# Moving the copies of the sample caches from the projection stage to the feed-forward loop of a two-layer decoder step

## The chip, the cores and the metric

The kernel runs on one core of a Trainium2 chip. The metric is the device time of one launch in microseconds (us). The kernel before took 3464.93 us as the median of three runs (3464.47 to 3470.57). A core has five instruction engines: TensorE (PE, matmuls), VectorE (DVE), ScalarE (ACT), GpSimd (POOL) and SyncE (SP, here only an issuer of DMAs), each with its own instruction stream. They meet at semaphores. Sixteen DMA engines move the data that SP, POOL and ACT ask for.

## The reference, cut to what matters

Two layers of a decoder trunk run one step for a prompt group (1024 tokens) and a sample group (8 sequences of 4 tokens) with the same weights. The outputs hold, beside the new activations, the caches of the sample group moved on by four rows:

```python
for layer in range(DEPTH):
    qa, ka, va, qb, kb, vb = mix_inputs(xp, *pre, pos_p)        # norm, one projection, rotary
    oa = dilated_attention_prompt(qa, ka, va)
    ob, _ = banded_attention(qb, kb, vb, WIN_B - 1, sink)
    xp = mix_output_and_ffn(xp, oa, ob, *post)                  # norms, w_out, SwiGLU
    qa, ka, va, qb, kb, vb = mix_inputs(xs, *pre, pos_s)
    full_a = jnp.concatenate([cache_a[layer], jnp.stack([ka, va], axis=2)], axis=1)
    full_b = jnp.concatenate([cache_b[layer], jnp.stack([kb, vb], axis=2)], axis=1)
    ...                                                         # attention over full_a, full_b
    new_a_s.append(full_a[:, t_len:])                           # 2044 old rows and 4 new ones
    new_b_s.append(full_b[:, t_len:])                           # 124 old rows and 4 new ones
    xs = mix_output_and_ffn(xs, oa, ob, *post)
```

The old rows of `new_a_s` and `new_b_s` are inputs. They go from DRAM to DRAM: 8176 KB for each of 8 sequences and each of 2 layers from `cache_a`, and 124 KB each from `cache_b`.

## The kernel before

All 1056 tokens (1024 prompt tokens and 32 sample tokens) are kept transposed, features on partitions, in `xm`. Each engine has one program, a loop over the two layers, and a layer has four stages. `meet` is a barrier of all engines, three per layer: after the projection and prompt attention, after the sample attention, and at the end of the layer.

**Projection and prompt attention.** A loop over four pairs of heads. In a pair PE projects four units of weights (K, Q, Q of the second mixer, V), then runs the prompt attention of both mixers. SP loads each unit into `w_raw` (`w_load`, L410, and L422), POOL splits it into a rounded part `w_hi` and a rest `w_lo` (`split_w`, L538 and L541), and PE multiplies with both (`product`, L375). After the four splits of a pair POOL issues four DMAs (L563, L566): the copies of two sequences of `cache_a` and `cache_b` to the outputs. POOL waits for them at the end of the layer only (`cache_out`). SP writes the pair's keys and values out (L430: `stage`, then `v_a`) and goes on to the weights of the next pair; after the last pair it loads masks and the caches of the first two sequences (`kv_load`, L445 to L449).

**Sample attention.** A loop over the 8 sequences.

**Output projection.** Eight units; POOL splits the weights (`split_o`, the same L538 and L541), PE multiplies, DVE adds to `xm` (`add_mixed`, L1098), ACT squares the sum for the next norm (`square_added`, L621).

**Feed-forward loop.** Eleven iterations f (`FI`), in each of which three tiles of weights of 1024 KB are loaded, j = 0, 1 (gate, up) and j = 2 (down). SP loads tile j into `f_raw[j % 2]` (L513, L517); ACT rounds it (`round_weights`, L769) to `f_hi[j]`; POOL writes the rest `f_lo[j]` (L587). SP issues tiles 0 and 1 of iteration f once POOL has split all three tiles of the iteration before (for f = 0: once it has split the last unit of the output projection), and tile 2 once tile 0 is split. PE waits at the head of an iteration for tiles 0 and 1 (`f_split`), does the six hidden pieces, waits for tile 2, and does the 24 down pieces. ACT's order around the first iteration is written out by hand:

```python
square_added(DC // 2 - 1, 0)
round_weights(0, 0)
square_added(DC // 2 - 1, 1)
norm_roots(l, 3)
round_weights(1, 0)
norm_hi(l, 3, hf2, g_hi)
```

In the loop ACT rounds tile 2 of f after the second hidden piece, and tiles 0 and 1 of f + 1 after the sixth.

Of the kernel before, what the change touches and what calls it, by code (L numbers as in the profile page):

```python
# [23 lines left out]
ds = bass.ds  # L24
# [7 lines left out]
NB, TS = 8, 4  # L32
# [7 lines left out]
LA, LB = 2048, 128  # L40
PAST = 4096
FF = 2816
FI = FF // (2 * P)
# [63 lines left out]
def trunk(nc, x_prompt, x_sample, cache_a, cache_b, attn_norm, w_in, q_norm_a, k_norm_a, q_norm_b,  # L107
# [5 lines left out]
    with ExitStack() as ctx:  # L113
# [176 lines left out]
        NGR = len(groups)  # L290
        groups_of = [[g for g in range(NGR) if groups[g][0] == s] for s in range(NST)]
        exps_to = [sum(1 + (m == "b") for m, _, _ in steps[:s + 1]) for s in range(NST)]
        NEXP = exps_to[-1]
        scores = Signal("scores", NP * NST)
# [10 lines left out]
        cache_out = Signal("cache_out", 16 * 2 * NB)  # L305
# [40 lines left out]
        def meet(eng, layer, k):  # L346

            eng.drain().then_inc(met, 1)
            eng.wait_ge(met, 5 + layer * 5 * MEETS + 5 * (k + 1))
            eng.sem_inc(waits_alone, 1)  # L350
# [179 lines left out]
        @block.gpsimd  # L530
        def _(pool):
            nc.gpsimd.memset(eps[:], EPS).then_inc(eps_set, 1)

            def split(l, k, raw_in, raw_count, hi_ready_, split_, raw, hi, lo):

                pool.wait_ge(raw_in.sem, raw_in.at(l, raw_count))
                pool.sem_inc(waits_alone, 1)
                nc.gpsimd.tensor_copy(hi, raw).then_inc(hi_ready_.sem, 1)  # L538
                pool.wait_ge(hi_ready_.sem, hi_ready_.at(l, k + 1))
                pool.sem_inc(waits_alone, 1)  # L540
                nc.gpsimd.tensor_tensor(lo, raw, hi.bitcast(F32), ALU.subtract).then_inc(split_.sem, 1)  # L541

            pool.drain().then_inc(met, 1)
            pool.wait_ge(met, 5)
            with pool.Fori(0, DEPTH) as l:
                for n, z in enumerate((q_rows_a[:], q_rows_b[:])):
                    nc.gpsimd.memset(z, 0.0).then_inc(zeroed.sem, 1)
                    pool.wait_ge(zeroed.sem, zeroed.at(l, n + 1))
                    pool.sem_inc(waits_alone, 1)

                def split_w(k, raw_count, slot):
                    split(l, k, w_raw_in, raw_count, w_hi_ready, w_split, w_raw[:], w_hi[:, slot], w_lo[:, slot])

                for u in range(2):
                    split_w(u, RAW[u], u)
                with pool.Fori(0, NP) as p:
                    for j in range(4):
                        pool.wait_ge(projected.sem, projected.at(l, 1 + 4 * p + j))
                        pool.sem_inc(waits_alone, 1)
                        split_w(2 + 4 * p + j, 32 + 80 * p + RAW_P[j], j % 2)  # L560
                    for b in range(2):

                        pool.dma_start(new_a_s[ds(l, 1), ds(2 * p + b, 1), 0:LA - TS].rearrange("l b t z h d -> (l b) (t z h d)"),  # L563
                                       cache_a[ds(l, 1), ds(2 * p + b, 1), TS:LA].rearrange("l b t z h d -> (l b) (t z h d)")
                                       ).then_inc(cache_out.sem, 16)
                        pool.dma_start(new_b_s[ds(l, 1), ds(2 * p + b, 1), 0:LB - TS].rearrange("l b t z h d -> (l b) (t z h d)"),  # L566
                                       cache_b[ds(l, 1), ds(2 * p + b, 1), TS:LB].rearrange("l b t z h d -> (l b) (t z h d)")
                                       ).then_inc(cache_out.sem, 16)
                meet(pool, l, 0)

                def split_o(i, dd):
                    split(l, 2 * dd + i, o_raw_in[i], 48 * (dd + 1), o_hi_ready, o_split,
                          f_raw[i][:, 0:D], f_hi[i][:, D:], f_lo[i][:, D:])

                split_o(0, 0)
                split_o(1, 0)
                meet(pool, l, 1)
                with pool.Fori(1, DC // 2) as dd:
                    for i in range(2):
                        pool.wait_ge(o_done[i].sem, o_done[i].at(l, dd))  # L580
                        pool.sem_inc(waits_alone, 1)
                        split_o(i, dd)
                with pool.Fori(0, FI) as f:
                    for j in range(3):
                        pool.wait_ge(f_hi_ready.sem, f_hi_ready.at(l, 3 * f + j + 1))
                        pool.sem_inc(waits_alone, 1)
                        nc.gpsimd.tensor_tensor(f_lo[j][:], f_raw[j % 2][:], f_hi[j][:].bitcast(F32), ALU.subtract  # L587
                                                ).then_inc(f_split.sem, 1)
                pool.wait_ge(cache_out.sem, cache_out.at(l, 16 * 2 * NB))
                pool.sem_inc(waits_alone, 1)  # L590
                meet(pool, l, 2)
# [3 lines left out]
        def _(act):  # L595
# [43 lines left out]
            with act.Fori(0, DEPTH) as l:  # L639
# [45 lines left out]
                with act.Fori(0, NP) as p:  # L685
# [22 lines left out]
                    def keep_probs(s):  # L708
                        for g in groups_of[s]:
                            _, a, b = groups[g]  # L710
                            if g >= 4:
                                act.wait_ge(mixed.sem, mixed.at(l, p * NDS + groups[g - 4][0] // 2 + 1))
                            act.wait_ge(p_turned.sem, p_turned.at(l, p * NGR + g + 1))
                            nc.scalar.activation(pt[:, g % 4, 0:(b - a) * P], ps[:, 4 + g % 2, 0:(b - a) * P],  # L714
                                                 ACT.Copy).then_inc(pt_ready.sem, 1)
# [426 lines left out]
        def _(pe):  # L1142
# [33 lines left out]
            with pe.Fori(0, DEPTH) as l:  # L1176
# [61 lines left out]
                with pe.Fori(0, NP) as p:  # L1238
# [40 lines left out]
                    def turn_probs(s):  # L1279
                        pe.wait_ge(probs.sem, probs.at(l, p * NST + s + 1))  # L1280
                        for g in groups_of[s]:
                            _, a, b = groups[g]
                            if g >= 2:
                                pe.wait_ge(pt_ready.sem, pt_ready.at(l, p * NGR + g - 1))
                            for c in range(a, b):
                                mm = pe.transpose(ps[:, 4 + g % 2, (c - a) * P:(c - a + 1) * P],  # L1286
                                                  p_buf[s % 4][:, c * P:(c + 1) * P], ident[:])
                            mm.then_inc(p_turned.sem, 1)
# [201 lines left out]
```

## Time and profile before

| | |
|---|---|
| median of three runs | 3464.93 us (3464.47 to 3470.57) |
| the profiled execution, its own time | 3459.93 us |
| its span, first to last instruction | 3458.4 us |
| mean granted TensorE clock | 0.930 of full speed |
| PE busy | 3126.1 us (90%) |
| POOL busy | 504.2 us (15%) |
| DMA, mean over the span | 96 GB/s |

The profile is one execution. Busy times are read engine by engine; what sets the time is read from the chain of work that ended last, which follows each instruction back to what released it. The layers begin at about 34 and 1740 us. In layer 0 the four pairs run from about 75 to 621 us, the sample attention to about 835, the output projection to 956, and the feed-forward loop from 971 to 1740. A line number is a line of the kernel. "Issue to landing" of a DMA is the time from the issuing instruction to the semaphore that tells of its end.

### The profile page before, as it was taken

The numbers are of one execution on the slowest core, as the hardware profiler recorded it, in microseconds if no ns is written. First come the engines' busy times: TensorE is split into PE (matmuls) and PEld (weight loads), VectorE is DVE, ScalarE is ACT, GpSimd is POOL, SyncE is SP. The second block draws the span as 40 slices with busy tenths as digits, with TensorE's granted clock in tenths as the row PEclk, the third lists the DMA queues.
The fourth block names the chain that finished last, engine by engine and source line by source line (L and its number), as shares of the span: only waits on it lengthen the run. The fifth ranks groups of instructions, "written<-read, shape, count | busy, mean of one in ns | idle before, by whom it ended". The sixth has DMA issues, their size and how long they took to land.

```text
span 3458.4 us, 52550 instructions
## 1 busy us (share of the span) xinstructions
PE 3126.1 (90%) x19146; PEld 2734.8 (79%) x19146; DVE 1365.4 (39%) x3140; ACT 866.9 (25%) x1714; POOL 504.2 (15%) x211
## 2 busy tenths in 40 slices
PE   5988888887989999999969889888878999999998
PEld 4867767434989999999967757753368999999998
DVE  5456456333333222222255465463244222322223
ACT  2244244212121212121123343351122212121210
POOL 1111110000211112121111101100002122211210
PEclk7989989888989999999989989989988999999999
DMA  4527429441211111111026256285321111111111
GB/s 148 177 72 228 155 87 279 140 138 47 86 37 49 36 61 40 45 36 61 12 83 222 86 162 222 86 248 154 110 75 49 37 61 36 49 36 61 37 48 50
DMA packets 181960, 332.61 MB, mean 96 GB/s; under 512 B 29808, under 2 KB 141744, under 8 KB 178992
## 3 DMA queue, kind: packets, MB, share of 16 engines
q1 hardware_dynamic: 170960, 194.43, 18.1%
q0 software_dynamic: 2816, 135.99, 11.8%
q8 instruction: 94, 1.54, 0.2%
q10 hardware_dynamic: 8032, 0.17, 0.1%
q14 instruction: 58, 0.48, 0.0%
HBM read 308.62 MB, written 157.94 MB: 135 GB/s over the span
## 4 chain that ended last, share of the span: by engine, by line
PE 80%; DVE 7%; issue 6%; ACT 5%; DMA 1%; DVEq 1%; ACTq 0%; SPq 0%
PE ps L375 61%; PE ps L1275 3%; PE ps L1300 2%; PE ps L1378 2%; PE ps L1352 2%; PE ps L1286 2%; PE ps L1380 2%; ACT pt L714 1%; PE ps L1195 1%; PE ps L1361 1%; ACT t_buf L701 1%; PE ps L1205 1%; DVE g_lo L852 1%; PE ps L1160 1%; DVE t_buf L837 1%
## 5 line engine op out<-in xcount | busy, mean ns | idle before, releaser
L375 PE MATMUL ps<-g_hi,f_hi 128*128 128x352 f32 x2496 | 815.5, 327 | 32.8 <-DVE g_lo L852 32.8
L375 PE MATMUL ps<-g_hi,f_lo 128*128 128x352 f32 x2496 | 811.2, 325 | 0.0
L375 PE MATMUL ps<-g_lo,f_hi 128*128 128x352 f32 x2496 | 809.7, 324 | 0.0
L375 PEld LDWEIGHTS ps<-g_hi,f_hi 128*128 128x128 f32 x2496 | 475.0, 190 | 38.4 <-DVE g_lo L852 38.2
L587 POOL TENSOR_TENSOR f_lo<-f_raw,f_hi 128x2048 fp32r<-128x2048 f32 x66 | 303.8, 4616 | 1212.0 <-ACT f_hi L769 1212.0
L375 PEld LDWEIGHTS ps<-g_hi,f_lo 128*128 128x128 f32 x2496 | 475.6, 191 | 0.0
L375 PEld LDWEIGHTS ps<-g_lo,f_hi 128*128 128x128 f32 x2496 | 475.6, 191 | 0.0
L1118 DVE TENSOR_TENSOR silu<-silu,ps 128x352 f32<-128x352 f32 x132 | 68.8, 521 | 820.2 <-ACT silu L791 820.2
L1128 DVE TENSOR_TENSOR xm<-xm,ps 128x352 f32<-128x352 f32 x528 | 271.1, 520 | 199.5 <-PE ps L375 199.5
L375 PE MATMUL ps<-a_hi,f_hi 128*128 128x352 f32 x1056 | 340.6, 323 | 0.0
L375 PE MATMUL ps<-a_hi,f_lo 128*128 128x352 f32 x1056 | 338.4, 320 | 0.0
L375 PE MATMUL ps<-a_lo,f_hi 128*128 128x352 f32 x1056 | 338.2, 320 | 0.0
L375 PE MATMUL ps<-h_hi,w_hi 128*128 128x352 f32 x864 | 297.6, 344 | 33.9 <-issue 19.3
L375 PE MATMUL ps<-h_hi,w_lo 128*128 128x352 f32 x864 | 286.7, 332 | 0.0
L375 PE MATMUL ps<-h_lo,w_hi 128*128 128x352 f32 x864 | 286.1, 331 | 0.0
L791 ACT ACTIVATE silu<-ps 128x352 f32<-128x352 f32 x132 | 61.3, 465 | 653.5 <-PE ps L375 653.3
L375 PEld LDWEIGHTS ps<-h_hi,w_hi 128*128 128x128 f32 x864 | 170.6, 197 | 41.1 <-issue 21.7
L375 PEld LDWEIGHTS ps<-a_hi,f_lo 128*128 128x128 f32 x1056 | 198.4, 188 | 0.0
L375 PEld LDWEIGHTS ps<-a_hi,f_hi 128*128 128x128 f32 x1056 | 198.1, 188 | 0.0
L375 PEld LDWEIGHTS ps<-a_lo,f_hi 128*128 128x128 f32 x1056 | 197.9, 187 | 0.0
L375 PEld LDWEIGHTS ps<-h_hi,w_lo 128*128 128x128 f32 x864 | 171.0, 198 | 0.0
L375 PEld LDWEIGHTS ps<-h_lo,w_hi 128*128 128x128 f32 x864 | 170.0, 197 | 0.0
(187 smaller groups left out, 3795.6 us busy)
## 6 DMA issues: line engine op xcount, KB each, us to landing
out_dram<-in_cache_a_dram POOLq DMA_DIRECT2D x16, 8176.0 KB, 39.8
f_raw<-in_w_gate_up_dram SPq DMA_DIRECT2D x44, 1024.0 KB, 6.3
near<-in_cache_a_dram SPq DMA_DIRECT2D x32, 1024.0 KB, 8.1
far<-in_cache_a_dram SPq DMA_DIRECT2D x32, 768.0 KB, 9.4
f_raw<-in_w_down_dram SPq DMA_DIRECT2D x22, 1024.0 KB, 4.8
w_raw<-in_w_in_dram SPq DMA_DIRECT2D x28, 512.0 KB, 3.8
x_spill<-xm SPq DMA_DIRECT2D x2, 4224.0 KB, 14.2
xm<-x_spill SPq DMA_DIRECT2D x4, 2112.0 KB, 7.7
```

Source lines behind the costliest of these rows:

```text
L375: mm = pe.matmul(out, left(a, c), right(b, c), start=(start and c == 0 and k == 0), stop=(stop and c == n - 1 and k == 2))
L587: nc.gpsimd.tensor_tensor(f_lo[j][:], f_raw[j % 2][:], f_hi[j][:].bitcast(F32), ALU.subtract).then_inc(f_split.sem, 1)
L701: nc.scalar.activation(p_buf[s % 4][:, 0:n], p_buf[s % 4][:, 0:n], ACT.Exp, scale=-1.0, bias=stats[:, 0, s % 4:s % 4 + 1], accum_out=stats ...
L791: nc.scalar.activation(silu[:, k % 2, :], ps[:, 2 * (k % 2), 0:W], ACT.Silu).then_inc(silued.sem, 1)
L1118: nc.vector.tensor_tensor(silu[:, k % 2, :], silu[:, k % 2, :], ps[:, 2 * (k % 2) + 1, 0:W], ALU.mult).then_inc(gated.sem, 1)
L1128: nc.vector.tensor_tensor(xs, xs, ps[:, 4 + (n * DC + d) % 4, 0:W], ALU.add).then_inc(ffn_added.sem, 1)
L1275: mm = pe.matmul(ps[:, 2 * hh + c // 512, 0:w], q[half, i * P:(i + 1) * P], kt[half, first + c:first + c + w], start=True, stop=True)
L1286: mm = pe.transpose(ps[:, 4 + g % 2, (c - a) * P:(c - a + 1) * P], p_buf[s % 4][:, c * P:(c + 1) * P], ident[:])
L1300: mm = pe.matmul(ps[half, 6 + d % 2, 0:P], v[:, tiles[c], half], pt[:, g % 4, (c % 4) * P:(c % 4 + 1) * P], start=(c == 0), stop=(c == len ...
L1352: mm = pe.matmul(ps[0:NS, 5, :], q_now_a[:, pr, :], kt_s[:, pr, 0:WIN], start=(pr == 0), stop=(pr == NP - 1))
L1378: pe.matmul(ps[0:NS, 5, :], pt_s[:, c, :], near[i][:, c, WA:], start=(c == 0), stop=False)
L1380: pe.matmul(ps[0:NS, 5, :], pt_s[0:NFAR, 4 + c, :], far[i][:, c, WA:], start=False, stop=False)
```

## The change

The four DMAs after the splits of a pair are taken out of the projection stage. The feed-forward loop on POOL, until now eleven iterations of three splits, becomes two loops: eight iterations in each of which the two copies of one sequence are issued ahead of the three splits, and three iterations of splits alone. The number of copies, their sizes, their queue (POOL's) and the wait for them at the end of the layer stay.

```diff
                         split_w(2 + 4 * p + j, 32 + 80 * p + RAW_P[j], j % 2)
-                    for b in range(2):
-
-                        pool.dma_start(new_a_s[ds(l, 1), ds(2 * p + b, 1), 0:LA - TS]...,
-                                       cache_a[ds(l, 1), ds(2 * p + b, 1), TS:LA]...
-                                       ).then_inc(cache_out.sem, 16)
-                        pool.dma_start(new_b_s[ds(l, 1), ds(2 * p + b, 1), 0:LB - TS]...,
-                                       cache_b[ds(l, 1), ds(2 * p + b, 1), TS:LB]...
-                                       ).then_inc(cache_out.sem, 16)
                 meet(pool, l, 0)
...
-                with pool.Fori(0, FI) as f:
+                def split_f(f):
                     for j in range(3):
                         pool.wait_ge(f_hi_ready.sem, f_hi_ready.at(l, 3 * f + j + 1))
                         pool.sem_inc(waits_alone, 1)
                         nc.gpsimd.tensor_tensor(f_lo[j][:], f_raw[j % 2][:], f_hi[j][:].bitcast(F32), ALU.subtract
                                                 ).then_inc(f_split.sem, 1)
+
+                with pool.Fori(0, NB) as b:
+                    pool.dma_start(new_a_s[ds(l, 1), ds(b, 1), 0:LA - TS]...,
+                                   cache_a[ds(l, 1), ds(b, 1), TS:LA]...
+                                   ).then_inc(cache_out.sem, 16)
+                    pool.dma_start(new_b_s[ds(l, 1), ds(b, 1), 0:LB - TS]...,
+                                   cache_b[ds(l, 1), ds(b, 1), TS:LB]...
+                                   ).then_inc(cache_out.sem, 16)
+                    split_f(b)
+                with pool.Fori(NB, FI) as f:
+                    split_f(f)
                 pool.wait_ge(cache_out.sem, cache_out.at(l, 16 * 2 * NB))
```

## Rows read from the trace of the kernel before

**Rows 1.** Page: busy time by engine; chain that ended last, by engine.
```profile
PE 3126.1 (90%) x19146; PEld 2734.8 (79%) x19146; DVE 1365.4 (39%) x3140; ACT 866.9 (25%) x1714; POOL 504.2 (15%) x211
...
PE 80%; DVE 7%; issue 6%; ACT 5%; DMA 1%; DVEq 1%; ACTq 0%; SPq 0%
```

**Rows 2.** Page, DMA issues: count, KB each, median us from issue to landing.
```profile
out_dram<-in_cache_a_dram POOLq DMA_DIRECT2D x16, 8176.0 KB, 39.8
```

**Rows 3.** Busy by stretch (stretch, length, engines, PEclk, DMA share, GB/s): copies running.
```profile
264.00:290.00 26.00, 26.00 (x178) 25.47 (x177) 14.72 (x26) 3.56 (x5) 2.20 (x5) 1.00 1.04 340
```

**Rows 4.** Timeline of POOL, layer 1, pair 0: start, us, then the instruction.
```profile
1841.58 0.54 POOL L563 DMA_DIRECT2D out_dram<-in_cache_a_dram  x1
1842.11 0.49 POOL L566 DMA_DIRECT2D out_dram<-in_cache_b_dram  x1
```

**Rows 5.** Busy by stretch, layer 1: where the packets of that copy begin.
```profile
1843.20:1844.00 0.80, 0.80 (x9) 0.80 (x8) 0.00 (x0) 0.00 (x0) 0.40 (x1) 1.00 3.87 1308
```

**Rows 6.** Issue to landing: L563 first issued at 133.15; L566 issued at 1842.11.
```profile
DMA to landing us min/median/max: 27.4/27.4/27.4
...
DMA to landing us min/median/max: 30.2/30.2/30.2
```

**Rows 7.** Issue to landing: v_a, L430, issued at 163.50; all w_raw, L410.
```profile
DMA to landing us min/median/max: 26.9/26.9/26.9
...
DMA to landing us min/median/max: 3.6/3.8/27.7
```

**Rows 8.** Timelines of POOL and PE, layer 0: next pair's weights split, and used.
```profile
193.46 2.35 POOL L541 TENSOR_TENSOR w_lo<-w_raw,w_hi 128x1024 fp32r<-128x1024 f32 x1 [0.18 <-POOL w_hi L538]
...
230.17 0.66 PE L375 MATMUL ps<-h_hi,w_hi 128*128 128x352 f32 x1 [2.81 <-issue]
```

**Rows 9.** Layer 1: SP's last cache load, its landing, PE's first use of caches.
```profile
2304.02 2.27 SPq L449 DMA_DIRECT2D last<-in_cache_b_dram  x1
...
DMA to landing us min/median/max: 15.1/15.1/15.1
...
2324.97 1.09 PE L1332 MATMUL ps<-ident,near 128*128 128x128 f32 x4 [0.90 <-DVEq L348]
```

**Rows 10.** Timeline of POOL, layer 0: last split of the output projection.
```profile
934.05 2.40 POOL L541 TENSOR_TENSOR f_lo<-f_raw,f_hi 128x1024 fp32r<-128x1024 f32 x1 [0.18 <-POOL f_hi L538]
```

**Rows 11.** Timeline of SP, layer 0: tiles 0 and 1 of f = 0; their landing.
```profile
937.08 1.06 SPq L513 DMA_DIRECT2D f_raw<-in_w_gate_up_dram  x2
...
DMA to landing us min/median/max: 5.1/6.2/7.4
```

**Rows 12.** Timeline of ACT, layer 0: the rounds of f = 0 and the square between.
```profile
946.53 1.90 ACT L769 ACTIVATE f_hi<-f_raw 128x2048 fp32r<-128x2048 f32 x1
956.99 1.08 ACT L621 ACTIVATE sq<-xm 128x1056 f32<-128x1056 f32 x1 [8.56 <-DVE xm L1098]
...
963.79 1.89 ACT L769 ACTIVATE f_hi<-f_raw 128x2048 fp32r<-128x2048 f32 x1
```

**Rows 13.** Chain that ended last, 925 to 1000 us: start, us, what.
```profile
959.67 3.79 PE ps L1160 x18
```

**Rows 14.** Iteration f = 0 to f = 1, layer 0: POOL, SP, landing, PE.
```profile
1000.86 4.60 POOL L587 TENSOR_TENSOR f_lo<-f_raw,f_hi 128x2048 fp32r<-128x2048 f32 x1 [30.48 <-ACT f_hi L769]
1031.55 9.21 POOL L587 TENSOR_TENSOR f_lo<-f_raw,f_hi 128x2048 fp32r<-128x2048 f32 x2 [26.09 <-ACT f_hi L769]
...
1005.77 1.05 SPq L513 DMA_DIRECT2D f_raw<-in_w_gate_up_dram  x2
...
DMA to landing us min/median/max: 5.1/6.8/8.6
...
1050.76 0.32 PE L375 MATMUL ps<-g_hi,f_hi 128*128 128x352 f32 x1
```

**Rows 15.** Waits, 1868 to 1899 us (copies), then 1899 to 1936 us (none).
```profile
PEld ps L1275 <- issue: 4.1, 12, 1.8
...
PEld ps L1286 <- issue: 3.3, 10, 1.6
```

More of the change, by code:

```diff
@@ L560, in _ @@
                         split_w(2 + 4 * p + j, 32 + 80 * p + RAW_P[j], j % 2)
-                    for b in range(2):
-                        pool.dma_start(new_a_s[ds(l, 1), ds(2 * p + b, 1), 0:LA - TS].rearrange("l b t z h d -> (l b) (t z h d)"),
-                                       cache_a[ds(l, 1), ds(2 * p + b, 1), TS:LA].rearrange("l b t z h d -> (l b) (t z h d)")
-                                       ).then_inc(cache_out.sem, 16)
-                        pool.dma_start(new_b_s[ds(l, 1), ds(2 * p + b, 1), 0:LB - TS].rearrange("l b t z h d -> (l b) (t z h d)"),
-                                       cache_b[ds(l, 1), ds(2 * p + b, 1), TS:LB].rearrange("l b t z h d -> (l b) (t z h d)")
-                                       ).then_inc(cache_out.sem, 16)
                 meet(pool, l, 0)
@@ L588, in _ @@
                                                 ).then_inc(f_split.sem, 1)
+                with pool.Fori(0, NB) as b:
+                    pool.dma_start(new_a_s[ds(l, 1), ds(b, 1), 0:LA - TS].rearrange("l b t z h d -> (l b) (t z h d)"),
+                                   cache_a[ds(l, 1), ds(b, 1), TS:LA].rearrange("l b t z h d -> (l b) (t z h d)")
+                                   ).then_inc(cache_out.sem, 16)
+                    pool.dma_start(new_b_s[ds(l, 1), ds(b, 1), 0:LB - TS].rearrange("l b t z h d -> (l b) (t z h d)"),
+                                   cache_b[ds(l, 1), ds(b, 1), TS:LB].rearrange("l b t z h d -> (l b) (t z h d)")
+                                   ).then_inc(cache_out.sem, 16)
+                    split_f(b)
+                with pool.Fori(NB, FI) as f:
+                    split_f(f)
                 pool.wait_ge(cache_out.sem, cache_out.at(l, 16 * 2 * NB))
```

## The prediction

> **What bounds the kernel now.** I read the page first: PE is busy 90% of the span and has 80% of the chain that ended last, POOL none [rows 1]. So a DMA issued by POOL costs nothing by itself; it can only cost through something that PE waits for. The question is therefore what shares the DMA engines with the copies, before and after, and how much cover that has. Next I read the copies: 16 of 8176 KB, 39.8 us in the median from issue to landing, two always behind one another [rows 2]. While they run the DMA engines are full (share 1.04, 340 GB/s), and PE is busy 26.00 of 26 us at full clock [rows 3]: the copies take nothing from PE directly.
>
> Then what they do to other DMAs. `v_a`, 512 KB, issued 30 us into a pair of copies, lands 26.9 us later; the next `w_raw`, 512 KB as well, takes up to 27.7 us where 3.8 us is the median [rows 7]. 163.50 + 26.9 is 190.4 us, the end of that pair of copies. So a small-piece load that meets a copy hardly moves until the copy is through. This is the fact on which all else rests.
>
> **What is removed.** Each pair loses four POOL issues of about 0.5 us [rows 4]. POOL next waits for a load, so they were off the path. The loads that the copies held back come earlier, but had cover: the next pair's first weights were split at 195.8 us and PE took them at 230.17 us, 34 us later [rows 8]. After the last pair the copies hold back SP's loads of masks and caches; in layer 1 the last one lands at 2304.02 + 15.1 = 2319.1 us, and PE begins on caches at 2324.97 us [rows 9], 5.9 us later. What sets that moment is the end of the attention. So the gain is nothing that I can show. Bounds: below 0 I see no reason for; above, gaps in which PE waits for no recorded event, which I compare between a stretch with copies and one without. The longest such entry is 4.1 us in 31 us against 3.3 us in 37 us [rows 15]; if all above the latter's rate came from copies it would be 4.1 - 3.3 x 31 / 37 = 1.3 us a pair, 11 us for eight. I take 0, the gaps being of one kind in both.
>
> **What is added: the first copy of a layer.** On POOL it is now queued right behind the last split of the output projection, which ends at 934.05 + 2.40 = 936.45 us [rows 10]. The same event frees SP, which issues tiles 0 and 1 of f = 0 at 937.08 us [rows 11]. So the copy and the two loads start together. Alone, tile 0 lands at 937.08 + 5.1 = 942.2 us; ACT takes it at 946.53 us [rows 11, 12]: a cover of 4.3 us.
>
> How long does one copy hold the engines? From issue to its first packets go 1843.2 - 1841.58 = 1.6 us [rows 4, 5]. The `cache_a` copy at the head of a pair lands 27.4 us after its issue; the `cache_b` copy behind it lands 30.2 us after its own, issued 0.53 us later, with the second `cache_a` copy already pushing [rows 4, 6]. So the hold is between 27.4 - 1.6 = 25.8 us and 30.2 + 0.53 - 1.6 = 29.1 us. I take 27 us, nearer the first, since `cache_b` is a sixty-sixth of the bytes and no second copy follows now. As the engines are full throughout, a load that meets the copy lands later by the hold, whichever of the two has a small start.
>
> Tile 0 then lands at 942.2 + 27 = 969.2 us. ACT is in order: the round of tile 0 (1.90 us) stands ahead of the last square of the norm, which now begins not at 956.99 but at 969.2 + 1.9 = 971.1 us [rows 12], **14.1 us later** (12.9 to 16.2 with the bounds of the hold). Behind that square is the whole norm, PE's sums from 959.67 us on being on the chain [rows 13], so nothing behind it absorbs the shift. Tile 1 lands some 3 us behind tile 0 (7.4 against 5.1 us, issued 0.7 us later [rows 11]), 972 us, and its round now stands at 963.79 + 14.1 = 977.9 us [rows 12]: covered. Two layers: **+28.2 us** (25.8 to 32.4).
>
> **What is added: the seven other copies of a layer.** They come at the head of f = 1 to 7 on POOL, that is, right after tile 2 of the iteration before is split, at 1000.86 + 4.60 = 1005.5 us; again the same event lets SP issue the next tiles 0 and 1, at 1005.77 us [rows 14]. Alone, tile 0 lands at 1010.9 and tile 1 at 1006.45 + 8.6 = 1015.1 us. With the hold these are 1037.9 and 1042.1 us. ACT rounds them (1.9 us each) until 1039.8 and 1044.0 us. POOL splits each in 9.21 / 2 = 4.6 us: tile 0 until 1044.4, tile 1 until 1049.0 us. PE wants both at 1050.76 us [rows 14]. So the 10.0 us of cover of today (the splits end at 1040.76 us) shrink to 1.8 us and the cost is nothing; at the upper bound of the hold the splits end at 1051.1 us and each of 14 such iterations would lose 0.3 us, 4 us in all. It is close: every us beyond costs 14 us. Tile 2 is issued after tile 0's split, when the copy is through, and keeps its cover. The two issues on POOL (1.0 us) stand in its 26 us of waiting ahead of a split [rows 14]. The wait for the copies at the layer's end finds them landed: the last begins at the end of the seventh of eleven iterations. No other wait is added.
>
> **The sum.** 3459.93 + 28.2 = 3488.1 us for the profiled execution. The median of the runs shown is 3464.93 us, 5.0 us above it; on that the forecast is **3493 us**.
>
> **A rule to weigh.** The two loads in rows 7 moved only as the copies ended. The Trainium skill (DMA: Bandwidth & Descriptors, section Queues, rings and completion order) says that each DMA engine goes round its queues and drains a whole packet of typically 9 to 17 descriptors from one before it turns to the next; by that a load of small pieces would need few turns, would get a good part of an engine, and the change would come out near no difference. No row here shows turns that favour the load, and `v_a` speaks against it. The rival that follows from it is the second below.
>
> **The rivals.**
> - **The later iterations overrun (chance 0.19).** If the hold with two loads of 1024 KB is 2 us over my upper bound, the splits end 2.3 us late in 14 iterations, 32 us more, with the first-copy stall itself 18 us a layer: about 3533 us; with half that excess, about 3517 us. It decides from a hold of 28.8 us. For it: only 1.8 us of cover are left. Against: 27.4 us to landing for a whole copy.
> - **The load gets its share (0.10).** If copy and loads split the engines evenly, each load takes about twice as long: tile 0 by about 937.08 + 2 x 5.1 = 947.3 us, 0.8 us late, tile 1 by 952.6 us, in time; 3465 to 3467 us. Against it: the 26.9 us of `v_a`. Here also belongs that the copies start too late to meet the loads, so that the change does nothing to the time.
> - **The loads win the start (0.08).** If POOL's loop entry holds the first copy back by 4 us or more, tile 0 is through, tile 1 lands at 937.8 + 7.4 + 27 = 972.2 us instead of its turn at 963.79 us, and its round (to 974.1 us) pushes the norm's last part by about 6 us: 12 us in two layers, 3477 us. Against it: the copy in rows 4 is issued as the split ends.
> - **Faster (0.06).** The copies now slow the prompt attention through waits that no record names. To beat 28 us it must give back over 3.5 us in each of eight pairs, nearly all of the 4.1 us in rows 15; at 4.1 us it is 33 - 28 = 5 us faster, 3460 us; with the first-copy stall at its lower end 3457 us. Against it: such gaps stand without copies too.
>
> **How the numbers follow.** The forecast as worked out has 0.57. About 0.2% (7 us) is what a measurement of this kernel can tell from no change. Slower by more: forecast, overrun and lost start, 0.57 + 0.19 + 0.08 = 0.84; within: 0.10; faster: 0.06. The range 3470 to 3530 us leaves out the faster case, the even share, and the far end of the overrun (0.03), 0.19 in all.
>
> **What would show it.** In the changed profile, tiles 0 and 1 of f = 0 take some 32 us from issue to landing in place of 5.1 and 7.4; ACT waits for that DMA ahead of L769 and its last square comes about 14 us later relative to the last split, in both layers; PE's idle stretch ahead of the loop is that much longer; the loads of f = 1 to 7 take 32 to 36 us and those of f = 8 to 10 about 5 to 9 again; POOL's splits of f = 1 to 7 end within 2 us of PE's need, and PE has no gap there; pairs and sample attention keep their length. I am wrong if the loads of f = 0 land in under 10 us, if PE stands at the head of f = 1 to 7, or if a pair gets shorter by more than 1 us.

## The result and the profile after

| | median of the runs | runs | span of the profiled execution |
|---|---|---|---|
| before | 3464.70 us (3454.24 to 3478.89) | 8 | 3458.4 us |
| after | 3492.14 us (3482.11 to 3508.30) | 8 | 3495.4 us |

The ratio is 1.0078, with a 95% interval of 1.0052 to 1.0105: 27.4 us slower. The forecast was 3493 us. The number came out right, though not for the whole of the reason given: one term was too small and another was left out, with opposite signs, as the section on the reasons shows.

The page of after: busy time by engine, the chain that ended last, and two rows of the DMA issues (KB each, median us from issue to landing).

```profile
PE 3125.9 (89%) x19146; PEld 2733.6 (78%) x19146; DVE 1362.2 (39%) x3140; ACT 869.6 (25%) x1714; POOL 502.9 (14%) x211
...
PE 77%; DVE 7%; issue 6%; ACT 5%; DMA 3%; DVEq 1%; ACTq 1%; POOL 0%; SPq 0%; POOLq 0%
...
out_dram<-in_cache_a_dram POOLq DMA_DIRECT2D x16, 8176.0 KB, 27.3
f_raw<-in_w_gate_up_dram SPq DMA_DIRECT2D x44, 1024.0 KB, 31.8
```

Against [rows 1, 2] PE's work is the same, and the chain has 3% of DMA in place of 1%. A copy lands in 27.3 us in the median, now that none stands behind another (in [rows 6] the first of a pair took 27.4 us), and the gate and up tiles take 31.8 us in the median.

The timeline of POOL, layer 0, around the loop's entry (start, us, instruction, idle time before it and what ended it):

```profile
927.02 2.40 POOL L541 TENSOR_TENSOR f_lo<-f_raw,f_hi 128x1024 fp32r<-128x1024 f32 x1 [0.18 <-POOL f_hi L538]
929.35 0.67 POOL L583 DMA_DIRECT2D out_dram<-in_cache_a_dram  x1
...
964.72 4.49 POOL L579 TENSOR_TENSOR f_lo<-f_raw,f_hi 128x2048 fp32r<-128x2048 f32 x1 [34.21 <-ACT f_hi L772]
...
1052.12 9.20 POOL L579 TENSOR_TENSOR f_lo<-f_raw,f_hi 128x2048 fp32r<-128x2048 f32 x2 [33.78 <-ACT f_hi L772]
```

SP's issue of tiles 0 and 1 of f = 0 in layer 0, with their time from issue to landing; then the same for f = 1 (issued at 1017.66), for f = 0 of layer 1 (2653.8), and for f = 9 (1568.8), where no copy is left:

```profile
930.05 1.06 SPq L513 DMA_DIRECT2D f_raw<-in_w_gate_up_dram  x2
...
DMA to landing us min/median/max: 32.5/33.6/34.6
...
DMA to landing us min/median/max: 32.2/33.3/34.3
...
DMA to landing us min/median/max: 31.2/32.3/33.4
...
DMA to landing us min/median/max: 5.3/6.4/7.6
```

The copy is issued as the split ends, 0.7 us ahead of the loads, and both loads then need 31 to 35 us where they needed 5.1 and 7.4 [rows 11].

ACT, which answers to [rows 12], and the chain from the load to PE's sums, which answers to [rows 13]:

```profile
962.63 1.91 ACT L772 ACTIVATE f_hi<-f_raw 128x2048 fp32r<-128x2048 f32 x1 [23.04 <-DMA f_raw<-in_w_gate_up_dram]
964.45 1.07 ACT L624 ACTIVATE sq<-xm 128x1056 f32<-128x1056 f32 x1
...
974.50 1.89 ACT L772 ACTIVATE f_hi<-f_raw 128x2048 fp32r<-128x2048 f32 x1
```

```profile
930.05 32.48 DMA f_raw<-in_w_gate_up_dram
...
964.45 1.08 ACT sq L624
...
965.79 4.55 DVE hf L840
...
970.39 3.79 PE ps L1163 x18
```

ACT stands 23.04 us for tile 0 and its last square follows at once. From the end of the last split to that square it is 964.45 - 929.42 = 35.0 us; before it was 956.99 - 936.45 = 20.5 us [rows 10, 12]. That is 14.5 us later. The chain then shows something that the prediction has no term for: DVE's add takes 4.55 us. The list by operation of after gives the add's 26 executions (ns, minimum, median, maximum); the second fence is the same add at the same place before:

```profile
L840 DVE TENSOR_TENSOR hf<-hf,sq x26: 1257/1259/4540, 827.3 to 2688.3; 128x1056 f32<-128x1056 f32 x26
```

```profile
958.35 1.26 DVE L837 TENSOR_TENSOR hf<-hf,sq 128x1056 f32<-128x1056 f32 x1 [1.47 <-ACT sq L621]
```

POOL splits tile 0 from 964.72 to 969.21 us; the add begins at 965.79 and ends at 970.33, 1.1 us after POOL. It takes 3.3 us longer than alone; that POOL's split is what holds it is tried below (split_waits).

PE, the head of f = 1, which answers to the last of [rows 14], and all that PE waits for in the loop of layer 0:

```profile
1062.65 0.32 PE L375 MATMUL ps<-g_hi,f_hi 128*128 128x352 f32 x1
```

```profile
PE ps L375 <- DVE g_lo L855: 8.5, 7, 5.1
```

No wait on POOL's `f_split` is left over: the splits of f = 1 end at 1061.32 us, 1.3 us ahead of PE's need, and over the 14 heads of f = 1 to 7 in both layers they end 1.3 to 2.3 us ahead.

Lengths read from the starts of PE's first instruction of each stage, in us, one profiled execution each (between is the first experiment below; the pairs run from PE's first projection matmul to its first one on caches):

| | before | after | between |
|---|---|---|---|
| eight pairs, sum | 1117.7 | 1109.7 | 1107.5 |
| output projection to first feed-forward matmul, layer 0 | 117.6 | 135.3 | 116.9 |
| the same, layer 1 | 117.7 | 134.1 | 117.7 |
| f = 0, layers 0 and 1 | 79.2, 79.2 | 80.4, 79.4 | 79.4, 79.2 |
| f = 1 to 9, each layer | 619.9 | 619.9 | 619.9 |

So the stall (how much longer the stretch ahead of the loop is) is 17.7 and 16.4 us, with f = 0 about 35 us in all; the pairs are 8.0 us shorter; 35 - 8 = 27, which is what the runs measured. The sample attention took 225 to 239 us in the executions profiled, whatever the kernel, and is left out as scatter: the spans of the two profiled executions differ by 37.0 us, as after's two sample attentions were 11.1 us longer together than before's, but so were between's, by 11.0 us, and between is no slower than before.

### The profile page after: what moved, and what is told of

Same layout as the page of the kernel before. It is cut to its first block, busy times and chain, and to the rows that moved or that the text cites. A ratio compares the mean times of both kernels' runs of the same rounds, so it can differ in the third digit from the quotient of the medians.

```text
span 3495.4 us, 52544 instructions
## 1 busy us (share of the span) xinstructions
PE 3125.9 (89%) x19146; PEld 2733.6 (78%) x19146; DVE 1362.2 (39%) x3140; ACT 869.6 (25%) x1714; POOL 502.9 (14%) x211
## 4 chain that ended last, share of the span: by engine, by line
PE 77%; DVE 7%; issue 6%; ACT 5%; DMA 3%; DVEq 1%; ACTq 1%; POOL 0%; SPq 0%; POOLq 0%
PE ps L375 59%; PE ps L1381 2%; PE ps L1278 2%; PE ps L1355 2%; PE ps L1303 2%; DMA f_raw<-in_w_gate_up_dram 2%; ACT pt L717 2%; PE ps L1383 2%; PE ps L1198 1%; PE ps L1289 1%; PE ps L1364 1%; ACT t_buf L704 1%; PE ps L1208 1%; ACT probs L704 1%; DVE g_lo L855 1%
## 5 line engine op out<-in xcount | busy, mean ns | idle before, releaser
L375 PE MATMUL ps<-h_hi,w_hi 128*128 128x352 f32 x864 | 298.6, 346 | 31.8 <-issue 18.2
## 6 DMA issues: line engine op xcount, KB each, us to landing
out_dram<-in_cache_a_dram POOLq DMA_DIRECT2D x16, 8176.0 KB, 27.3
f_raw<-in_w_gate_up_dram SPq DMA_DIRECT2D x44, 1024.0 KB, 31.8
x_spill<-xm SPq DMA_DIRECT2D x2, 4224.0 KB, 14.5
```

What stands on the lines that cost most here:

```text
L375: mm = pe.matmul(out, left(a, c), right(b, c), start=(start and c == 0 and k == 0), stop=(stop and c == n - 1 and k == 2))
```

## The experiments

Each ratio is to runs of the kernel before on the same chip, so times of different chips are not compared to a few us. Diffs are against after (those of split_late against between, of copy_behind_q against before), and shortened; lines that only come in elsewhere are left out: `copy(b)` stands for the two DMAs of sequence b, `split_tile(f, j)` for POOL's wait and split of one tile, `split_f(f)` for the three of an iteration, `split_unit(p, j)` for the wait and split of one unit of a pair.

**Each copy behind the loads.** The copies stay in the loop, but stand behind the split of tile 1.

```diff
                 with pool.Fori(0, NB) as b:
-                    copy(b)
-                    split_f(b)
+                    split_tile(b, 0)
+                    split_tile(b, 1)
+                    copy(b)
+                    split_tile(b, 2)
```

> All copies stay in the feed-forward loop, but each is issued on POOL behind the split of tile 1 of its iteration and not at its head. By the trace of before that split ends 10 us ahead of the next head, tile 2 has landed by then, and the next loads are issued 34 us later, so no load meets a copy. Theory (the loss is the stall of the first tiles of a layer behind the first copy): both stalls go, the loads of f = 0 land 5 to 9 us after issue again, and the time is that of before less what the emptier projection stage gives back, 3455 to 3466 us. Rival (copies cost in the feed-forward loop wherever they stand, by slowing PE or the engines around it): it stays above 3480 us, and an iteration is longer than 68.9 us.

Measured: 3454.76 us against 3464.86 us for before, ratio 0.9974 (0.9961 to 0.9988), 0.2 us under the range that was expected. POOL in layer 0, then the landing of all 44 gate and up loads:

```profile
965.54 4.53 POOL L578 TENSOR_TENSOR f_lo<-f_raw,f_hi 128x2048 fp32r<-128x2048 f32 x1 [11.73 <-ACT f_hi L780]
970.02 0.67 POOL L586 DMA_DIRECT2D out_dram<-in_cache_a_dram  x1
...
DMA to landing us min/median/max: 4.9/6.3/8.6
```

The same copies in the same loop cost nothing once tiles 0 and 1 are through before they start. The cost of the change is the place within the iteration, not the stage.

**No copies at all.** The two DMAs and the wait for them are left out, so the old rows of the outputs are not written.

```diff
-                with pool.Fori(0, NB) as b:
-                    copy(b)
-                    split_f(b)
-                with pool.Fori(NB, FI) as f:
+                with pool.Fori(0, FI) as f:
                     split_f(f)
-                pool.wait_ge(cache_out.sem, cache_out.at(l, 16 * 2 * NB))
```

> The copies of the old cache rows are left out altogether (new_a_s and new_b_s get only their four new rows a sequence). It gives the price of the copies in the projection stage of before, by taking them from there without putting them anywhere. Theory: they cost little there, so 3453 to 3466 us, within 5 us of the kernel with the copies between the splits. Rival (the copies slowed the prompt attention, and the changed kernel loses more in the feed-forward loop than the total shows): under 3450 us, with each pair at least 1 us shorter.

Measured: 3457.51 us, ratio 0.9984 (0.9973 to 0.9996). That is the floor, 7 us under before, and between stands on it. The copies themselves cost nothing in the loop that these runs can tell; in the projection stage they cost some 7 us (1.4 to 9.4 by the interval).

**Only the first copy moved behind the loads.**

```diff
+                split_tile(0, 0)
+                split_tile(0, 1)
+                copy(0)
+                split_tile(0, 2)
-                with pool.Fori(0, NB) as b:
+                with pool.Fori(1, NB) as b:
                     copy(b)
                     split_f(b)
```

> Only the first copy of a layer is moved, from the head of f = 0 to behind the split of tile 1 of f = 0; the seven others stay at the heads of f = 1 to 7, where they meet the loads of those iterations. Theory (the later seven are covered, if narrowly): as the kernel with all copies between the splits, within 5 us, 3455 to 3470 us; tiles 0 and 1 of f = 1 to 7 still take 31 to 35 us to land and PE has no gap at their heads. Rival (part of the loss is in the later iterations): 3472 us or more.

Measured: 3461.95 us, ratio 0.9992 (0.9977 to 1.0006). The first copy of each layer carries the loss: with it moved nothing is lost against before. The other 14 still delay their loads, and ACT still waits for them (group of waits: us, times; then all 44 loads), but PE does not:

```profile
ACT f_hi L782: 129.4, 28
...
DMA to landing us min/median/max: 5.0/31.9/35.0
```

Both layers' f = 1 to 9 take 619.9 us, as in between. That it is 7.2 us over between by the medians has no place in the two traces. The intervals of the two ratios overlap, so it may be no difference at all; that the other 14 copies cost a few us isn't excluded either.

**Two copies at the head of f = 0.** This doubles the suspected hold.

```diff
+                copy(0)
+                copy(1)
+                split_f(0)
+                split_f(1)
-                with pool.Fori(0, NB) as b:
+                with pool.Fori(2, NB) as b:
```

> Two copies are issued at the head of f = 0 and none at that of f = 1; all else as in the changed kernel. Dose of the cause. Theory (the first load moves only when all copies queued ahead are through): the load of tile 0 of f = 0 lands about 58 us after issue in place of 32, and each layer loses 26 to 27 us more: 52 to 54 us over the changed kernel. Rival (load and copies share the engines evenly): the load lands at most a few us later than in the changed kernel, and the time moves by under 10 us.

Measured, in a single run: 3539.46 us. The landing of tiles 0 and 1:

```profile
DMA to landing us min/median/max: 58.7/59.8/60.9
```

Tile 0 lands 26.2 us later than with one copy (58.7 - 32.5): the hold of a second copy, and nothing of an even share. The stage ahead of the loop took 161.9 and 159.5 us, 26.6 and 25.4 us over after's, 52.0 us together. The time itself is 47.3 us over after's median, under the 52 to 54 us that were expected; one run can't size that difference.

**POOL's first split waits for the norm's sums.** This takes the split out of the add's way.

```diff
+                copy(0)
+                pool.wait_ge(sq_summed.sem, sq_summed.at(l, 4))
+                split_f(0)
-                with pool.Fori(0, NB) as b:
+                with pool.Fori(1, NB) as b:
```

> The changed kernel, but in f = 0 POOL's first split waits until PE has summed the squares of the norm. In the changed kernel that split begins 1.1 us ahead of DVE's last add of squares, and the add takes 4.54 us in place of 1.26. Theory (the add is held until POOL's split is through, which adds 3.3 us a layer to the stall): the add takes 1.26 us again, ACT's roots follow its square after 6.5 us and not 9.75, and the time falls by 6.6 us to 3485 us; tile 0's later split is still done before that of tile 1 begins. Rival (the longer add is an effect of the DMAs or of the clock): it stays at 4.5 us and the time at 3492 us.

Measured: 3489.23 us against 3460.88, ratio 1.0088 (1.0069 to 1.0107). DVE and POOL in layer 0:

```profile
961.67 1.26 DVE L850 TENSOR_TENSOR hf<-hf,sq 128x1056 f32<-128x1056 f32 x1 [15.11 <-ACT sq L634]
...
972.28 4.93 DVE L865 TENSOR_TENSOR g_lo<-hf,g_hi 128x1056 fp32r<-128x1056 f32 x1
...
967.11 8.99 POOL L578 TENSOR_TENSOR f_lo<-f_raw,f_hi 128x2048 fp32r<-128x2048 f32 x2 [39.86 <-PE ps L1173]
```

The add is back at 1.26 us, so it was POOL's split that held it. But both splits now run until 976.10 us, and DVE's subtraction `g_lo` takes 4.93 us and ends at 977.21, where after has 2.52 us. The stall before the loop is 16.1 and 15.6 us, near after's 17.7 and 16.4: the hold was moved to the next such instruction, not removed, and the expected gain was missed. So the hold is shown by the length of the add, and what it costs only by the stages: 14.5 + 3.3 us in layer 0 against a stall of 17.7, 13.2 + 3.3 us in layer 1 against 16.4.

**ACT's order changed.** The round of tile 0 stands behind the last square and the roots.

```diff
                 square_added(DC // 2 - 1, 0)
-                round_weights(0, 0)
                 square_added(DC // 2 - 1, 1)
                 norm_roots(l, 3)
+                round_weights(0, 0)
                 round_weights(1, 0)
```

> The changed kernel with ACT's round of tile 0 of f = 0 put behind the norm's roots, ahead of the round of tile 1, so that the late load no longer stands in front of the last square. Theory (the late load cost 14 us because it stood in ACT's order ahead of the norm; what is left is the load's own lateness against the head of f = 0): ACT takes tile 0 about 32 us after its issue, the norm's last part begins some 7 us late instead of 14, and POOL's two splits now meet DVE's subtractions; a stall of 7 to 11 us a layer, 3469 to 3478 us. Rival (the order of ACT does not matter, PE waits for the tiles in any case): within 5 us of 3492 us. Other rival (the norm's chain covers the load wholly): within 5 us of the kernel with the copies between the splits.

Measured: 3479.69 us against 3460.88, ratio 1.0052 (1.0033 to 1.0071). POOL in layer 0, and PE's first matmul of the loop:

```profile
966.99 10.01 POOL L579 TENSOR_TENSOR f_lo<-f_raw,f_hi 128x2048 fp32r<-128x2048 f32 x2 [34.12 <-ACT f_hi L772]
...
977.32 0.66 PE L375 MATMUL ps<-g_hi,f_hi 128*128 128x352 f32 x1 [15.54 <-POOL f_lo L579]
```

The stall falls to 10.5 and 9.7 us. The part that went was the norm queued behind ACT's wait; the part that stays is the late loads themselves: PE now stands for POOL's two splits, which end at 977.00 us. The time is 1.7 us above the range that was expected.

**Two copies at the heads of f = 1, 2 and 3.** This overruns the cover.

```diff
+                split_tile(0, 0)
+                split_tile(0, 1)
+                copy(0)
+                split_tile(0, 2)
+                with pool.Fori(1, 4) as b:
+                    copy(2 * b - 1)
+                    copy(2 * b)
+                    split_f(b)
+                copy(NB - 1)
```

> The first copy stands behind the split of tile 1 of f = 0, and the others go in twos at the heads of f = 1, 2 and 3, the last alone at the head of f = 4. Theory (a later iteration covers a hold of 28 to 29 us and no more): the loads of f = 1 to 3 land 58 to 61 us after issue, and PE waits 24 to 26 us at the head of each of these six iterations, 145 to 155 us in all, about 3605 us; f = 4 costs nothing. Rival (the later iterations have far more cover than worked out): under 3500 us.

Measured, in a single run: 3620.63 us, above the 3605 us that were expected. PE's waits in layer 0 (us, times, longest), and PE after the first of them:

```profile
PE ps L375 <- POOL f_lo L578: 73.1, 3, 24.6
```

```profile
1070.00:1072.00 2.00, 2.00 (x7) 2.00 (x8) 0.00 (x0) 0.00 (x0) 0.00 (x0) 0.50 0.00 0
...
1076.00:1078.00 2.00, 2.00 (x15) 2.00 (x14) 0.00 (x0) 0.00 (x0) 0.00 (x0) 1.00 0.00 0
```

The second fence is the busy time by stretch: start and end, length, PE, PEld, DVE, ACT and POOL busy, then the granted clock as a share of full speed, the DMA share and GB/s. PE waits 24.4 us each time, at three heads in each of two layers, so the cover of [rows 14] is real and ends where it was read. After each wait the clock is at half (1.2 GHz) until 1074.7 us: 16 matmuls spaced by 0.29 us, where 0.16 is the spacing at full clock. That is 4.86 - 16 x 0.16 = 2.3 us more per wait, and iteration 3, with no wait at its end, took 71.2 us, 2.3 over the usual 68.9 (619.9 / 9). 6 x (24.4 + 2.3) = 160 us; the run is 159.8 us over before's median.

**POOL's splits in the pairs at the time of before, without copies.** On top of between, POOL waits after the splits of a pair until the attention is half way, as the copies made it wait for the next weights before.

```diff
                         split_w(2 + 4 * p + j, 32 + 80 * p + RAW_P[j], j % 2)
+                    pool.wait_ge(masked.sem, masked.at(l, p * NST + 16))
```

> The kernel with the copies between the splits, with one wait added on POOL: after a pair's four splits it goes on to the next pair's first split only when DVE has masked 16 of the pair's 32 score tiles, which is where the kernel before, held up by its copies, did those splits. No copy runs there. Theory (what the projection stage gives back is that POOL's splits no longer meet DVE's long multiplies): DVE's multiplies beside those splits are stretched as in the kernel before, some 1 to 2 us in each of six pairs, and the time rises by 5 to 10 us towards that of the kernel before, 3460 to 3466 us. Rival (the copies' DMA traffic slowed the pairs): pairs as short as without the wait, 3453 to 3457 us.

Measured: 3459.05 us, 0.9997 (0.9986 to 1.0008), between the ranges of the theory and of the rival. To compare it with between on one chip, both ran again:

> The kernel with the copies between the splits once more, on one chip with the two below, since what the projection stage gives back is a matter of 2 to 10 us. Both theories: 5 to 12 us under the kernel before.

> The same with POOL's splits of the next pair put back to where the kernel before did them, no copy near. Theory (the splits that meet DVE's multiplies are what the kernel before paid): 4 to 10 us over the kernel with the copies between the splits. Rival (the copies' traffic): within 2 us of it.

Measured: 3457.76 us, 0.9988 (0.9977 to 1.0000), and 3464.96 us, 1.0008 (0.9995 to 1.0021), against 3460.35 us for before. Between is 2.6 us under before here, not the 5 to 12 us that were expected, where it was 10.1 us under in the first comparison. Moving the splits late, with no copy in the stage, makes the kernel 7.2 us slower by the medians of one chip, as the theory said; the two intervals overlap only from 0.9995 to 1.0000. DVE and POOL in a pair, first before, then between, then split_late:

```profile
332.21 2.37 DVE L971 TENSOR_SCALAR t_buf<-t_buf,stats 128x128 f32<-128x128 f32 x1
...
332.14 2.35 POOL L541 TENSOR_TENSOR w_lo<-w_raw,w_hi 128x1024 fp32r<-128x1024 f32 x1 [0.18 <-POOL w_hi L538]
```

```profile
327.32 0.29 DVE L982 TENSOR_SCALAR t_buf<-t_buf,stats 128x128 f32<-128x128 f32 x1
...
299.02 1.05 POOL L538 CAST w_hi<-w_raw 128x1024 fp32r<-128x1024 f32 x1 [36.53 <-DMA w_raw<-in_w_in_dram]
```

```profile
318.20 1.09 POOL L538 CAST w_hi<-w_raw 128x1024 fp32r<-128x1024 f32 x1 [59.45 <-DVE stats L967]
...
328.26 1.33 DVE L979 TENSOR_TENSOR stats<-stats 128x1 f32<-128x1 f32 x1
...
327.23 2.34 POOL L541 TENSOR_TENSOR w_lo<-w_raw,w_hi 128x1024 fp32r<-128x1024 f32 x1 [0.18 <-POOL w_hi L538]
```

With the copies in the way POOL splits the next weights 24 us later (322.99 us in before's timeline, 299.02 in between's; 318.20 with the late wait), in a part of the attention where DVE has a chain of small instructions, and holds them. DVE's busy time on the page tells it too: 1365.4 us before and 1367.5 with the late splits, 1353.6 to 1355.8 in between.

How the held instructions become 7.2 us is not shown. The busy time by stretch of the four pairs of layer 0, in before, between, split_late and split_late_again:

```profile
60.12:621.89 561.77, 488.57 (x3281) 403.58 (x3282) 318.46 (x841) 215.44 (x557) 62.97 (x48) 0.90 0.50 158
60.33:615.00 554.67, 480.07 (x3281) 397.95 (x3282) 308.90 (x841) 215.63 (x557) 55.56 (x32) 0.92 0.14 37
58.86:612.45 553.59, 478.76 (x3281) 397.05 (x3282) 316.67 (x841) 215.10 (x557) 54.86 (x32) 0.92 0.14 37
59.80:621.15 561.35, 485.74 (x3281) 400.64 (x3282) 317.72 (x841) 215.72 (x557) 54.85 (x32) 0.91 0.14 37
```

DVE is busy 8 to 10 us longer wherever the splits are late. But PE's idle time is the same in all four (73.2 to 75.6 us); what differs is PE's busy time, and it goes with the granted clock, a mean over stretches at 1.2 and at 2.4 GHz. The two executions with late splits are alike in DVE and differ by 7.8 us in the length of the pairs, at clocks of 0.92 and 0.91. Over both layers they took 1109.6 and 1121.4 us, the first less than before's 1117.7 and close to between's 1107.5. So the 7.2 us rest on timed runs alone. The timed runs agree with a part of the clock in it (median 0.932 in between_again, 0.930 in split_late_again and in before); whether late splits lower the clock, or the clock varies beside them, was not tried.

**Copies in the projection stage, behind the next pair's splits.** If only the late splits cost, this is as good as between; if the copies' traffic costs, it is as bad as before.

```diff
+                for j in range(4):
+                    split_unit(0, j)
+                with pool.Fori(1, NP) as p:
+                    split_unit(p, 0)
+                    split_unit(p, 1)
+                    copy(2 * p - 2)
+                    copy(2 * p - 1)
+                    split_unit(p, 2)
+                    split_unit(p, 3)
+                copy(NB - 2)
+                copy(NB - 1)
```

> The copies go back to the projection stage, as in the kernel before, but two at a time behind the split of the second weight of the next pair, so that the loads and splits of those weights come early in the attention, ahead of the copies, and the copies then run under the rest of it; the last two follow the last pair's splits as in the kernel before. Theory (splits, not traffic): POOL's splits stand at 69 to 80 us of a pair (109 to 119 in the first), and the time is within 3 us of the kernel with the copies between the splits. Rival (the copies' traffic slows the attention): within 3 us of the kernel before. The loads of a pair's third weight meet the copies, with some 30 us of cover by the trace of before.

Measured: 3489.55 us against 3460.35, ratio 1.0076 (1.0057 to 1.0095). Both expectations were missed. The splits are early, as meant; but the two copies of `cache_a`, issued from 315 us on, land until 316.63 + 52.0 = 368.6 us, across the head of the next pair. PE's first matmul of that pair, here and in between (the second run):

```profile
369.04 0.66 PE L375 MATMUL ps<-h_hi,w_hi 128*128 128x352 f32 x1 [9.00 <-issue]
```

```profile
357.64 0.65 PE L375 MATMUL ps<-h_hi,w_hi 128*128 128x352 f32 x1 [3.31 <-issue]
```

PE stands 9.00 us at the loop's head, for no event, where it stands 3.31 us in between. The six such heads of the two layers come to 48.2 us here and to 18.8 us in between: 29.4 of the 30.6 us by which the eight pairs are longer (1141.3 against 1110.7 us). The DMA view gives a place for it: queue, packets, MB and share of the engines, first here from 350 to 363 us, then here from 358 to 370, where the copies end, then between (second run) from 345 to 360:

```profile
q0 software_dynamic: 65, 4.25, 98.4%
q1 hardware_dynamic: 64, 0.02, 0.6%
q14 instruction: 1, 0.01, 0.1%
```

```profile
q8 instruction: 3, 0.05, 2.3%
```

```profile
q8 instruction: 3, 0.05, 1.5%
```

One instruction packet passes in the 13 us before 363; those of the other instruction queue come only as the copies end. That PE stands at the head for these packets was not tried by itself. Six of the eight pairs are 4 to 7 us longer than between's; the last pair of each layer is not, and no head of a next pair follows it. Apart from the gaps the pairs are about as long as in between, so no sign is left that the traffic slows the attention itself.

## Why the prediction was right, and where it was not

- **The loads of f = 0 hardly move while a copy runs: right.** Tile 0 took 32.5 and 31.2 us to landing in the two layers, 27.4 and 26.2 us more than before, where a hold of 27 us was taken. The square came 14.5 us later in layer 0, where 14.1 was worked out; in layer 1 it was 13.2. What [rows 7] showed as a fact is seen closer in the DMA view of after, from 934 to 955 us (queue, packets, MB, share):

```profile
q0 software_dynamic: 103, 6.74, 96.1%
q1 hardware_dynamic: 95, 0.10, 2.2%
```

  By these counts the queues take turns nearly one to one, 103 packets and 95, but the copy's packet is 65 KB (6.74 MB / 103) and the load's is 1 KB. The rule weighed in the prediction, turns between queues by packets (the Trainium skill, DMA: Bandwidth & Descriptors, section Queues, rings and completion order), agrees with this trace in the taking of turns; that a turn drains typically 9 to 17 descriptors does not show for the load, which moved one record of 1 KB for each of the copy's. The second rival, the even share, fell on that point, and two_first (58.7 us) confirms it.
- **"Nothing behind it absorbs the shift": right, but the term was too small.** The stall is 17.7 and 16.4 us, not 14.1. The missing 3.3 us in each layer are the add L840, which now meets POOL's split of tile 0. The step that failed is the shift of ACT's order without that of POOL's: a split that ran before the square now runs beside the add. The trace of before could have warned, where the same add, at other places of the output projection, takes up to twice its time beside POOL's shorter splits:

```profile
L837 DVE TENSOR_TENSOR hf<-hf,sq x26: 1257/1259/2550, 834.3 to 2654.7; 128x1056 f32<-128x1056 f32 x26
```

- **The seven other copies are covered: right.** 1.8 us of cover was worked out, 1.3 to 2.3 us was left, and f = 1 to 9 take 619.9 us in both kernels. first_late and two_later show it from both sides: 14 copies at the heads cost no wait of PE, and two at a head cost PE 24.4 us. The overrun, the first rival, fell.
- **The removal gains nothing: wrong.** The pairs are 1.0 us shorter each in the mean, at the limit that the prediction set itself, and five of the eight are over it. In timed runs the stage gives back some 7 us, inside the bounds of 0 to 11 us. The step that failed is the cover of 34 us that the prediction saw for the next pair's splits [rows 8]: it was cover against PE's need only, and that the splits have a price where they run was not asked. split_late, which puts them back with no copy near, is 7.2 us slower. The gaps that no event ends, on which the bounds rested, are not the place, since PE's idle time in the pairs is no longer in before than in between. Whether the price is DVE's held instructions, PE's lower clock in these stretches, or the one by the other, stays open, and so does its size to better than a few us, since the ratios' intervals are 8 to 9 us wide.
- **The sum.** 28.2 - 0 was forecast. By stages it is 35 - 8 = 27. Two errors of about 7 us cancelled, so that the number came within 1 us is luck.
- **Faster (0.06): fell,** though the pairs did get shorter. With the copy behind the loads that gain is all that is left, and between is the fastest version that leaves nothing out: 0.26% and 0.12% under before in its two comparisons, the second at the edge of what the runs can tell.

## What to carry to other kernels

A bulk copy in DRAM was free here where no load started while it ran, or where the load's cover was longer than the copy: issue it behind the loads of the iteration, not at the event that also frees them. When a stall is moved, list every engine's instructions that slide with it, and see which then run beside which; GpSimd's and VectorE's instructions were no free neighbours here. A cover is read in two ways: the time until the result is needed, and what the work meets at its new place.

## What the runs showed of the hardware

- A GpSimd subtraction of SBUF tiles held the VectorE instructions shown here, which began while it ran, until about its own end: 4.54 us in place of 1.26 for the add, 4.93 us for `g_lo` in split_waits, 2.37 in place of 0.29 for a small multiply of before. The Trainium skill (SBUF — State Buffer, section Who interferes with whom) says that a VectorE instruction with two SBUF inputs contends with a GpSimd one that reads SBUF, by ports that the two share under an exclusive lock. The traces agree for the add and for `g_lo`: in after the add ends 1.1 us behind the split. The multiply has one tile and a column as inputs, and that sentence does not settle it.
- TensorE's gap at the head of a next pair is 2.8 to 3.7 us in between's second run, with no copies running, and 6.3 to 9.6 us in copy_behind_q, with copies running up to it or across it; where it is 9.0 us, the instruction queue's packets come late as well. The cause is argued from these rows, not shown.
- After a wait of 24.6 us TensorE was granted half its clock (1.2 GHz) for 4.9 us, and each such wait cost about 2.3 us more than its length.
